# Neighbourhood attention in an encoder layer: key tiles of 8x16 grid cells, exp(bias) as a bf16 factor, values beside ones

## The edit

- A key tile is now 8 rows by 16 columns of the grid, so 16 key tiles cover the grid, and each meets only the queries that can see it: 11 to 15 rows by 24 or 32 columns. q and k are projected for a pair of heads at a time; keys are reordered when they are copied out of PSUM, and values are projected from a reordered copy of the normalised input, which VectorE makes (`x0_chunk`).
- The bias no longer enters PSUM. ScalarE takes exp of each head's bias table, GpSimd multiplies it by a 0/1 mask, and VectorE multiplies exp(score) by that table, in bf16 (`na_bias`).
- Values lie in the order 64 values, 64 ones, 64 values, so that one matmul gives the weighted values in one half of the partitions and the denominator in the other; the result comes out transposed already. The reciprocal of the denominator is exp(-ln(x)) on ScalarE (`na_rcn`), the division a product on VectorE (`na_norm`).
- The loop has 16 steps (4 pairs of heads by 4 bands of 8 key rows). 24 projection groups run before it, and 24 inside it, two in each of the first 12 steps; VectorE copies those 24 out. The tables of the first two heads are made after the last tile of the front.
- In the first layer norm, ScalarE makes 1/sqrt by ln and exp. The first projections (q and k of two head pairs) run in pieces of 128 tokens right after each of the first four transposes. The weights are still loaded in the order v, q, k.

```diff
+QC0 = (0, 8, 24, 40)
+QW = (24, 32, 32, 24)
+QCO = (0, 24, 56, 88)
+QR = ((0, 12), (5, 15), (13, 15), (21, 11))
...
         for i in range(4):
-            start_order += [("t", i)] + ([("p", 0, 7 + i)] if i else [])
...
+            start_order += [("t", i)] + [("piece", kd, 0, x, i) for x in range(2) for kd in "qk"]
+        for tb in range(3):
+            gs = [("p", "v", tb, k) for k in range(4)]
+            if tb >= 1:
+                gs = [("p", kd, tb, x) for x in range(2) for kd in "qk"] + gs
...
+        late = [("q", 3, 0), ("k", 3, 0), ("v", 3, 0), ("v", 3, 1), ("v", 3, 2), ("v", 3, 3), ("q", 3, 1), ("k", 3, 1)]
+        late += [(kd, tb, x) for x in (2, 3) for tb in range(4) for kd in "qk"]
...
GpSimd
+            for h in range(8):
+                t = EB[(h // 2) % 2][:, h % 2]
...
+                pool.go(e.tensor_tensor(out=t[:, 15:19, :], in0=t[:, 3:7, :], in1=mk[:, 15:19, :], op=ALU.mult), g_eb)
+                pool.go(e.tensor_tensor(out=t[:, 19:22, :], in0=t[:, 8:11, :], in1=mk[:, 19:22, :], op=ALU.mult), g_eb)
+                pool.go(e.tensor_tensor(out=t[:, 0:15, :], in0=t[:, 0:15, :], in1=mk[:, 0:15, :], op=ALU.mult), g_eb)
...
TensorE
-                for c0 in range(0, n, 512):
-                    c1 = min(n, c0 + 512)
-                    pe.go(e.matmul(out=na_scores(u)[:, c0:c1], lhsT=identb, rhs=Bh[h % 4][:, moff + c0:moff + c1], start=True,
-                                   stop=False))
...
+            def scores(n, k):
...
+                pe.wait_ge(a_pT, 4 * n + k - 1)
...
+                for s in range(2):
+                    q = qT[hb % 2][64 * s:64 * s + 64].rearrange("p (r c) -> p r c", c=64)
+                    o = pp[k % 2][:, s * 512:s * 512 + nr * w].rearrange("p (r c) -> p r c", c=w)
+                    pe.go(e.matmul(out=o, lhsT=kT[hb % 2][64 * s:64 * s + 64, B * 512 + k * 128:B * 512 + k * 128 + 128],
+                                   rhs=q[:, r0:r0 + nr, QC0[k]:QC0[k] + w], start=True, stop=True), p_sc if s == 1 else None)
+            def weighted(m, parts, first, last, sem_):
+                hb, a, _ = na_target(m)
+                if first:
+                    pe.wait_ge(v_yna, 2 * (m - 1))
...
+                    pe.wait_ge(v_P, 4 * s + k + 1)
...
+                        pe.go(e.matmul(out=o, lhsT=vaug[:, 4 * B + k, hb, 64 * side:64 * side + 128],
+                                       rhs=p[:, lo - r0:hi - r0, c0 - QC0[k]:c1 - QC0[k]],
...
+            for n in range(17):
+                gs = step_groups(n)
+                bulk, tail = na_parts(n) if n >= 1 else ([], [])
+                if n < 16:
+                    scores(n, 0)
+                    scores(n, 1)
+                if n >= 2 and na_parts(n - 1)[1]:
+                    weighted(n - 1, na_parts(n - 1)[1], False, True, p_av)
+                for g in gs[0:1]:
+                    na_proj(*g)
+                if n < 16:
+                    scores(n, 2)
+                    scores(n, 3)
+                for g in gs[1:2]:
+                    na_proj(*g)
+                if bulk:
+                    weighted(n, bulk, True, not tail, p_blk if tail else p_av)
...
ScalarE
+            na_table(0)
+            na_table(1)
...
+            def na_rcn(m):
+                r = rcn[m % 2]
+                act.wait_ge(p_av, m)
+                act.wait_ge(v_yna, 2 * (m - 2))
+                act.go(e.activation(out=r[0:64], in_=bank(6)[64:128], func=AF.Ln), a_lnD)
+                act.go(e.activation(out=r[64:128], in_=bank(7)[0:64], func=AF.Ln), a_lnD)
+                act.wait_ge(a_lnD, 2 * m)
+                act.go(e.activation(out=r, in_=r, func=AF.Exp, scale=-1.0), a_rcn)
+            for n in range(17):
+                for k in (0, 1):
+                    if n < 16:
+                        na_exp(n, k)
+                if n >= 2:
+                    na_rcn(n - 1)
+                for k in (2, 3):
+                    if n < 16:
+                        na_exp(n, k)
+                if n in (0, 1, 4, 5, 8, 9):
+                    na_table(2 + n // 4 * 2 + n % 4)
...
VectorE
+            def x0_chunk(tb, k):
+                dve.wait_ge(a_x0T, 4 * tb + 4)
...
+                dve.go(e.tensor_copy(out=x0p[k if tb < 3 else 4 + k].rearrange("p a (r c) -> p a r c", r=8),
+                                     in_=x0T[:, :, tb * 512:(tb + 1) * 512].rearrange("p a (r c) -> p a r c", r=8)
+                                     [:, :, :, 16 * k:16 * k + 16]), v_x0p)
...
+                if i >= 4 and i % 4 < 2:
+                    x0_chunk(i // 4 - 1, 2 * (i % 4))
+                    x0_chunk(i // 4 - 1, 2 * (i % 4) + 1)
...
+            def na_bias(n, k):
...
+                for t, r, nr in pieces:
+                    tt(p[:, :, r:r + nr, :], p[:, :, r:r + nr, :], EB[hb % 2][:, :, t:t + nr, c:c + w], ALU.mult,
+                       v_P if (t, r, nr) == pieces[-1] else None)
+            def na_norm(m):
+                hb, a, _ = na_target(m)
+                dve.wait_ge(a_rcn, m)
+                for s in range(2):
+                    h = slice(64 * s, 64 * s + 64)
+                    tt(y_naT[h, hb, a * 512:(a + 1) * 512], bank(6 + s)[h], rcn[m % 2][h], ALU.mult, v_yna)
+            for n in range(17):
+                gs = step_groups(n)
+                if n < 16:
+                    na_bias(n, 0)
+                    na_bias(n, 1)
+                for g in gs[0:1]:
+                    na_evict(*g)
+                if n >= 2:
+                    na_norm(n - 1)
+                if n < 16:
+                    na_bias(n, 2)
+                    na_bias(n, 3)
+                for g in gs[1:2]:
+                    na_evict(*g)
+            na_norm(16)
```

More of the change, by code:

```diff
@@ L62, in alloc @@
         return self.a.at(off, shape, dt)
[L65 to L89, removed]
@@ L92, in _na_tables @@
-def _na_tables(rpb):
[L93 to L113, removed]
@@ L116, in _na_offsets @@
[L116 to L126, removed]
+QC0 = (0, 8, 24, 40)
+QW = (24, 32, 32, 24)
+QCO = (0, 24, 56, 88)
+QR = ((0, 12), (5, 15), (13, 15), (21, 11))
+NTR = 22
+TABLE_ROWS = list(range(-3, 12)) + [0, 1, 2, 3] + [5, 6, 7]
@@ new lines, in _na_tables @@
+def _na_tables(rpb):
+    kl = np.arange(128)[:, None, None] // 16
+    kc = np.arange(128)[:, None, None] % 16
+    qrel = np.array(TABLE_ROWS)[None, :, None]
+    row_ok = (kl >= qrel - 4) & (kl <= qrel + 3)
+    row_ok[:, 15:] = True
+    dr = np.clip(kl - qrel + 7, 0, 14)
+    bias = np.zeros((8, 128, NTR, 112), np.float32)
+    mask = np.zeros((128, NTR, 112), np.float32)
+    for k in range(4):
+        qc = (QC0[k] + np.arange(QW[k]))[None, None, :]
+        c0 = np.clip(qc - 8, 0, 48)
+        col_ok = (16 * k + kc >= c0) & (16 * k + kc < c0 + 16)
+        dc = np.clip(16 * k + kc - qc + 15, 0, 30)
+        sl = slice(QCO[k], QCO[k] + QW[k])
+        mask[:, :, sl] = row_ok & col_ok
+        bias[:, :, :, sl] = rpb[:, np.broadcast_to(dr, (128, NTR, QW[k])), np.broadcast_to(dc, (128, NTR, QW[k]))]
+    return bias[:, :, 0:15].reshape(8, 128, 1680), mask.reshape(128, NTR * 112)
@@ L238, in build_program @@
         NX = 8
-        xs = [A.at(RB + 4 * KB * i, [128, D], F32) for i in range(NX)]
-        xb = [A.at(RB + 37 * KB + 2 * KB * i, [128, D], BF16) for i in range(4)]
+        xs = [A.at(RB + 4 * KB * (i + 1), [128, D], F32) for i in range(NX)]
+        xb = [A.at(RB + 36 * KB + 2 * KB * i, [128, D], BF16) for i in range(4)]
         y_naT = A.at(RB, [128, 4, T], BF16)
@@ L245, in build_program @@
         ph = Bump(A, RC, TOP)
[L246 to L264, removed]
+        wna = [ph.alloc([128, 8, 512], BF16) for _ in range(3)]
+        qT = [ph.alloc([128, T], BF16) for _ in range(2)]
+        kT = [ph.alloc([128, T], BF16) for _ in range(2)]
+        vaug = ph.alloc([128, 16, 4, 192], BF16)
+        p_lo = ph.top
+        Pt = [[ph.alloc([128, 2, 15 * QW[k]], BF16) for k in range(4)] for _ in range(3)]
+        rowgb = A.at(p_lo, [1, 2, D], F32)
+        rowone = A.at(p_lo + 8 * KB, [1, 128], F32)
+        x0p = [A.at(p_lo + 9 * KB + 2 * KB * k, [128, 8, 128], BF16) for k in range(4)]
+        x0p += [A.at(RB + 28 * KB + 2 * KB * k, [128, 8, 128], BF16) for k in range(4)]
+        EB = [ph.alloc([128, 2, NTR, 112], BF16), A.at(RB + 16 * KB, [128, 2, NTR, 112], BF16)]
+        nraw = ph.alloc([128, 1680], F32)
+        namask = ph.alloc([128, 2464], BF16)
+        nh = Bump(A, cb.top, 12 * KB)
+        rcn = [nh.alloc([128, 512], F32) for _ in range(2)]
         HGQ, HGF, HGB, HGO = 0, 1, 2, 3
@@ L383, in build_program @@
         for i in range(4):
-            start_order += [("t", i)] + ([("p", 0, 7 + i)] if i else [])
[L385 to L399, removed]
-        def na_bank(g):
[L402 to L409, removed]
+            start_order += [("t", i)] + [("piece", kd, 0, x, i) for x in range(2) for kd in "qk"]
@@ new lines, in build_program, with na_group, na_target @@
+        late += [(kd, tb, x) for x in (2, 3) for tb in range(4) for kd in "qk"]
```

(161 more changed lines are left out.)

147 lines of the change are left out of this document (53 added, 94 removed).

## The program it belongs to

```python
x = layer_norm(x, ln_emb_g, ln_emb_b)
proj = x @ w_in
na_q, na_k, na_v, ... = jnp.split(proj, _split_points(), axis=-1)   # 512 columns each
y_na = neighbourhood_attention(na_q, na_k, na_v, na_rpb)

def neighbourhood_attention(q, k, v, rpb):
    row_start = jnp.clip(jnp.arange(rows) - kh // 2, 0, rows - kh)      # kh = 8, rows = 32
    c0 = jnp.clip(qcol - NA_KW // 2, 0, GRID_W - NA_KW)                 # NA_KW = 16, GRID_W = 64
    valid = (kc >= c0[..., None]) & (kc < c0[..., None] + NA_KW)
    def one_row(r):
        ...
        s = jnp.einsum('bhnqd,bhanjd->bhnqaj', q_row, k_blk) * scale
        s = jnp.where(valid[:, :, None, :], s + bias, -jnp.inf)
        p = jax.nn.softmax(s.reshape(B, H, ncb, NA_QB, kh * NA_KB), axis=-1).reshape(s.shape)
        return jnp.einsum('bhnqaj,bhanjd->bhnqd', p, v_blk)
    ...
# then: HGRN2 branch, memory attention, merge, layer norm, feed-forward, layer norm
```

## Baseline

| | before |
|---|---|
| median of the executions | 1319.47 us |
| span of the profiled execution, slowest core | 1320.1 us |
| PE busy over the span | 1226.2 us (93%) |
| VectorE busy | 767.3 us (58%) |
| ScalarE busy | 550.5 us (42%) |
| GpSimd busy | 265.2 us (20%) |
| window 0 to 50 us: PE / VectorE / ScalarE busy | 35.28 / 33.53 / 19.20 us |
| window 50 to 104 us: the same | 53.68 / 32.50 / 26.93 us |
| window 104 to 211 us: the same | 94.50 / 24.88 / 76.70 us |

### Profiler output for the unedited kernel

How to read it: one execution, slowest core, us unless ns; L and a number is a source line. 1 busy time by engine, 2 the same in 40 slices (tenths; PEclk the granted TensorE clock), 3 DMA queues, 4 the chain that set the end, 5 groups by cost and what they waited for, 6 DMA issues and landing times.

```text
span 1320.1 us, 19163 instructions; the slowest of 8 cores (1307.8 to 1320.1 us)
## 1 busy us (share of the span) xinstructions
PE 1226.2 (93%) x7604; PEld 606.9 (46%) x7744; DVE 767.3 (58%) x1259; ACT 550.5 (42%) x976; POOL 265.2 (20%) x253
## 2 busy tenths in 40 slices
PE   5998988798898698899999999999999999999997
PEld 2444544545454444544444444454444444444443
DVE  6761222487879732544444556996356647563588
ACT  3555776658676534722222223771321120213232
POOL 0007340052433321044444432000000000000000
PEclk9999999899999799899999999999999999999999
DMA  9701040111111532754433317426051212320022
GB/s 194 234 0 57 30 66 2 16 17 17 17 17 17 96 65 25 161 111 79 77 68 68 68 64 187 117 33 96 5 91 33 32 33 43 54 33 0 32 112 112
DMA packets 43374, 85.18 MB, mean 65 GB/s; under 512 B 2706, under 2 KB 25618, under 8 KB 42260
## 3 DMA queue, kind: packets, MB, share of 16 engines
q0 software_dynamic: 30480, 39.85, 20.3%
q1 hardware_dynamic: 12804, 44.09, 9.9%
HBM read 110.67 MB, written 13.11 MB: 94 GB/s over the span
## 4 chain that ended last, share of the span: by engine, by line
PE 75%; ACT 9%; DVE 9%; DMA 3%; issue 3%; POOL 1%; SPq 0%; DVEq 0%; ACTq 0%; POOLq 0%
PE pp L1088 17%; PE pp L1099 16%; PE pp L1049 13%; PE pp L1054 6%; ACT big L1109 6%; PE pp L867 5%; PE pp L747 4%; PE pp L1071 3%; PE pp L864 2%; PE pp L772 2%; PE pp L783 2%; PE pp L751 2%; DVE big L1378 2%; ACT big L1195 1%; DVE big L1463 1%
## 5 line engine op out<-in xcount | busy, mean ns | idle before, releaser
L1109 ACT ACTIVATE big<-pp 128x512 f32<-128x512 f32 (+4 forms) x582 | 373.8, 666 | 665.2 <-PE pp L1088 264.9
L1378 DVE TENSOR_TENSOR big<-pp,big 128x512 f32<-128x512 f32 (+2 forms) x496 | 322.1, 656 | 313.0 <-PE pp L1054 133.1
L1088 PE MATMUL pp<-big 128*128 128x512 bf16 x1002 | 222.5, 379 | 1.5 <-ACT big L1109 0.3
L1099 PE MATMUL pp<-big 128*128 128x512 bf16 x1004 | 221.4, 379 | 1.1
L1049 PE MATMUL pp<-big 128*128 128x512 bf16 x752 | 181.2, 381 | 2.2 <-ACT big L1109 1.4
L1099 PEld LDWEIGHTS pp<-big 128*128 128x128 bf16 x1024 | 100.3, 98 | 120.8
L1088 PEld LDWEIGHTS pp<-big 128*128 128x128 bf16 x1024 | 99.6, 98 | 118.5 <-ACT big L1109 0.5
L867 PE MATMUL pp<-big 128*128 128x512 bf16 x490 | 120.8, 394 | 9.7 <-ACT big L1109 7.2
L1049 PEld LDWEIGHTS pp<-big 128*128 128x128 bf16 x768 | 75.3, 98 | 92.4 <-issue 2.5
L1054 PE MATMUL pp<-big 128*128 128x512 bf16 x376 | 97.9, 380 | 0.4
L655 POOL TENSOR_TENSOR big<-big 128x512 bf16<-128x512 f32 (+1 forms) x64 | 71.2, 1136 | 73.8 <-DVE big L1484 73.6
(11 more groups left out here) (115 smaller groups left out, 1160.9 us busy)
## 6 DMA issues: line engine op xcount, KB each, us to landing
big<-x SPq DMA_DIRECT2D x32, 512.0 KB, 10.7
big<-w_ff POOLq DMA_DIRECT2D x16, 1024.0 KB, 9.3
y<-big SPq DMA_DIRECT2D x25, 512.0 KB, 2.6
big<-w_mg POOLq DMA_DIRECT2D x8, 768.0 KB, 8.2
big<-y SPq DMA_DIRECT2D x9, 512.0 KB, 15.9
big<-w_hgs POOLq DMA_DIRECT2D x16, 256.0 KB, 3.9
big<-nab SPq DMA_DIRECT2D x8, 448.0 KB, 3.7
big<-w_na POOLq DMA_DIRECT2D x3, 1024.0 KB, 13.9
```

The source lines that it names most:

```text
L1088: pe.go(e.matmul(out=bk, lhsT=w1[g % 2][:, kc, fb * 128:(fb + 1) * 128], rhs=x1T[:, kc, tb * 512:(tb + 1) * 512], start=(kc == 0), stop=(k ...
L1099: pe.go(e.matmul(out=bk, lhsT=hT[g_ % 3][:, fb, i * 128:(i + 1) * 128], rhs=w2[g_ % 3][:, fb, hf * 512:(hf + 1) * 512], start=(g_ == g and ...
L1109: act.go(e.activation(out=out, in_=in_, func=func, scale=scale), s)
L1378: dve.go(e.tensor_tensor(out=out, in0=in0, in1=in1, op=op), s)
```

## Forecast, written ahead of the run

Two chains were taken to bound the kernel until the attention ends: VectorE in the front, exp and scores in the loop. With the change, 109 + 106 + 3 = 218 us, 5 us earlier, later work unchanged: 1314 us, range 1294 to 1337.

## On the chip

New time over old: 1.0137, so slower.

The changed kernel is slower by 1.4%: ratio to before 1.0137, 95% interval 1.0117 to 1.0158. (Its median, 1350.76 us against 1319.25, holds three of six executions in which one die ran at a lower clock; the ratio leaves them out, and the others took 1335.96 to 1338.48 us.)

A forecast was written before the change was run, and what follows sets the result against it.

The forecast's parts named there:

- The step of the loop: Each of 16 attention steps: a chain of exps, Ln, products, weighted sums and scores, 6.6 us; two projections fit beside it.
- the other side: In the loop: VectorE's products, slowed beside GpSimd's table work, make a step 8 us; attention ends near 240, kernel 1337 us.
- The front: Before the loop: VectorE's tiles at 4.16 us, reordering copies and some 8 us held by weights; last tile at about 95 us.
- The twelve reordering copies: In the front, on VectorE: they add 6 to 12 us before the last tile.
- The first tables behind the front: After the last tile: two tables through ScalarE, a load and 6 us of GpSimd; first product at about 109 us.
- No lasting effect behind the attention: After the attention: everything later starts when it has ended and is unchanged.

## Looking back

### Why the prediction was wrong

The forecast was 1314 us, no change within 2%, with the attention ending 5 us earlier than before. It ended 18.3 us later, and the kernel lost 1.4%. There is no single culprit: the attention itself became cheaper, but four costs of 6 to 9 us each were put on the path to its end, and together they outweigh that. Undone one at a time, each brought the first HGRN2 projection, which starts when the attention has ended, forward from 243.4 us: by 8.3 us with GpSimd's masking of the last four heads' tables left out, by 8.4 with extra matmuls that kept TensorE's clock up, by 8.8 with the weights loaded in the order q, k, v, and by 6.5 with the first two tables made during the front. With the last three edits in one kernel, which leaves nothing out, the time is 0.998 of that before; with all four, and so without the masks of four heads, it is 0.990.

In the terms of the sum, on the profiled core: the first product was put at 109 us and came at 117.2, and the way from there to the end was put at 109 us (16 steps of 6.6 and 3 more) and took 127.8. The second term is the larger miss.

- **The step of the loop, 6.6 us by a chain of exps, logarithms, products and weighted sums: right for a quiet step, wrong as the price of all sixteen.** Quiet steps took 6.5 to 6.6 us (one 6.1). In them TensorE, with the two projections that were said to fit beside the chain, was busy 6.16 of 6.58 us; no run separates the chain from TensorE's work, so that the number fits is in part luck. About 10 us of the 19 that the loop took more are the six steps in which GpSimd multiplied a table, 3.5 are the three steps without projections at granted clocks of 0.78, 0.69 and 0.50, and 7 are the end: the last step and what follows it took 16.4 us instead of 9.6. With TensorE kept busy the end still took 14.0, so 4.4 us of it were priced too low at the full clock already.
- **VectorE's products slowed beside GpSimd, step 8 us, attention at 240 us, kernel 1337 us: named as the other side and held unlikely, and close to what came.** The cause was real: two products took 4.74 us beside GpSimd and 0.53 and 0.66 without it, and four steps with such products took 34.9 us, for 26.5 with GpSimd's masking left out there. But it made some 10 us, not the 22 that were given to it; the first fifteen steps took 7.4 us each on average, and the clock, the end and the later front made up the rest. That the total was met is luck. The trace of the kernel before had the rate of GpSimd's mask work, and the forecast used it only for the start, not for the VectorE instructions that run beside it.
- **The clock was not in the sum.** The last four steps have no projection, TensorE was busy about half the time in them (3.82 of 7.73 us in the first, 4.79 of 8.00 in the third), the granted clock went to 0.50, and the first HGRN2 projections paid too (64 matmuls in 16.5 us; 14.0 at the full clock in a kernel that kept TensorE busy). Work taken off TensorE was counted as neutral; it cost 6 us ahead of the first HGRN2 projection and 2.5 in it. Ten useless groups of matmuls gave those back.
- **The front, last tile at 95 us: it ended at 101 on that core.** The mechanism was right: q and k are used first and their weights come last, and VectorE waits for the transposes behind them. The size was off: the wait was put at 8 us and was 12.5 and 4.8 us. The twelve reordering copies, put at 6 to 12 us without a row to show it, took about 4.5. And 4.16 us a tile held in the kernel before only for its early tiles (from the eighth on they were 5.6 us apart, behind a wait for ScalarE); the changed kernel did reach 4.0 where nothing held it up, so this reading did no harm.
- **The first tables behind the front, first product at 109 us: it came at 117.2.** 6 us of that are the later front. The way behind the front, two rounds of ScalarE and GpSimd with a load between them into the buffer that the first table had to leave, was put at 14 us and took 16; its size was seen, its price not avoided.
- **No lasting effect behind the attention: right within 3 us.** The last down projection started 15.7 us later for 18.3 us at the end of the attention.

### What to carry to other kernels

When work moves from one engine to others, price each step with what runs beside it: a table that GpSimd multiplies can hold up the VectorE products that run beside it for much longer than they take alone (here 4.74 us for 1.19). Before relieving TensorE, ask what will be left for it in each stretch, since its clock can fall there (here to 0.50), and the next stretch starts at the lower clock (here 16.5 us for 14.0). And when the order of use changes, change the order of the loads with it: here one line, the order of three weight blocks, was worth 0.6%.

### What the runs showed of the hardware

- A VectorE product of two bf16 operands in SBUF can wait for whole GpSimd instructions. The first of the two products begun at 150.83 ended at 151.84, 0.40 us after GpSimd's product of 128x336 (150.62 to 151.44); the second, begun at 151.76, ended at 155.57, 0.52 us after the one of 128x1680 (151.52 to 155.05). The Trainium skill, page "SBUF — State Buffer", section "SBUF: two separate sides", says that VectorE and GpSimd share a pair of ports under "an exclusive lock, not a bandwidth split", also for a VectorE instruction with two SBUF inputs against a GpSimd one that reads SBUF. The trace agrees: VectorE paid by whole instructions. GpSimd paid less: in the loop its 1680-column product took 3.35 to 3.66 us and its 336-column one 0.81 to 1.23, and where it ran beside the layer norm 4.22 and up to 1.79.
- The bf16 product by pieces of 24 or 32 adjacent elements runs at 0.53 us for 720 columns and 0.66 for 960, that is 0.54 ns a column beside a fixed part of 0.14 us; the layer norm's instructions with two f32 tensors (SCALAR_TENSOR_TENSOR) took 1.23 to 1.29 us for 1024.
- ScalarE changed between Ln and Exp in every step without a table load in between; on the profiled core there is one load at 1.27 us and the next at 243.49, with the sigmoid behind the attention.
